# HGRN2 pairs of a hybrid trunk: the forward state scan placed among the backward gate work

## The chip, the cores and the metric

One Trainium2 chip, all eight cores. Each core runs the same program on its own tokens and its own copy of the weights; nothing passes between the cores. The metric is device time in microseconds of the slowest core, for one whole inference step (two layers).

## What is computed

Each core holds 1024 tokens of width 1024 (cores 0 to 3: four prompt sequences of 256 tokens each; cores 4 to 7: one latent sequence of 1024). A layer is: adaLN modulation, LayerNorm, one input projection that feeds Fourier mixing, six bidirectional retention heads and six bidirectional HGRN2 heads, an output projection with residual and LayerNorm, and a SwiGLU FFN with residual and LayerNorm. The change touches HGRN2 alone, per head and direction:

```
log_f = logaddexp(log(lb), log1p(-lb) + log_sigmoid(f_logit));   k = (1 - lb) * sigmoid(-f_logit)
b = cumsum(log_f) within a chunk
inter = (q * exp(b)) @ S                                  # S: 64 x 64 state of the head
A[i, j] = sum_d q[i, d] k[j, d] exp(b[i, d] - b[j, d])    # j <= i
o = inter + A @ v
S = exp(b_last) * S + (k * exp(b_last - b))^T @ v         # one update per chunk, in order
```

The backward direction is the same on the flipped sequence, with its own gate logits. The final states of both directions are outputs (a state per prompt sequence, so the scan also stores its state at each 256 tokens).

## The kernel before

Activations lie transposed in SBUF: features on the 128 partitions, 1024 tokens along the free dimension. Everything is written by hand as a list of operations `P.op(engine, ..., reads, writes)`; each engine (TensorE = PE, ScalarE = ACT, VectorE = DVE, GpSimd = POOL, SyncE = SP) runs its own operations strictly in the order in which the list names them, and `emit` derives the semaphore waits from the `reads` and `writes` keys. A wait is also put between two operations of the same engine when one depends on the other (PE alone is excepted), and that counts for a buffer that is written again as well as for a result that is read.

Per layer there are three retention pairs (line 706 on) and then three HGRN2 pairs (line 769 on), a pair being two heads of 64 that share the partitions. An HGRN2 pair does, in this order:

1. gate, value and query projections for the pair (PE, results through ACT);
2. for `d` = 0 (forward), then `d` = 1 (backward), the gate preprocessing in two halves of 512 tokens: forget projections and Sigmoid (L797, ACT); k (L800, DVE); Ln (L804, ACT); the chunk-wise cumulative sum (L807, DVE); for `d` = 1 two subtractions each (L813, L815, DVE); Relu, Exp, Exp (L818, L820, L822, ACT); then the products that make decay columns, queries and keys (L828 to L839, DVE); last, eight transposes of the keys (L673, PE) and their copies (L843, ACT);
3. `gla_pair`: the state scan over chunks of 32 tokens, in 16 steps that alternate between the directions (forward from tile 0 up, backward from tile 7 down); then for eight tiles scores and outputs; then `finish_pair` (RMS norm and gating).

A step of the scan treats one tile of 128 tokens, four chunks, in one direction: one matmul of the keys with the block-spread values into a PSUM bank `PU` (L481), one masked product of that bank into the scratch `um`, a half of tile T1 (L484, DVE, 512 columns), and four state updates one after another (L514, DVE, 128 columns; each needs the state that the one before it wrote). After each update ACT copies the state to bf16 for the output matmuls (L523). The states go round in `sst`, four slots per direction and four more for the states that are stored (L518, SP). The start states of the two directions are loaded at the head of `gla_pair` (L471, SP) and copied (L472, ACT). In retention the same function runs with one chunk per tile (L489, L492).

The scratch tiles T0 to T4 are shared: T1 is k in step 2 and `um` in step 3, T0 is the gate values in step 2 and the output sum in step 3. Weights come through a ring that GpSimd's DMA queue fills ahead.

Of the kernel before, what the change touches and what calls it, by code (L numbers as in the profile page):

```python
# [10 lines left out]
ALU = mybir.AluOpType  # L11
# [144 lines left out]
def K2(name):  # L156
    return [name + "_0", name + "_1"]


def build_program(stop=None):  # L160
# [28 lines left out]
    with st:  # L189
# [41 lines left out]
        def tt(i):  # L231
            return t32[:, i, :]
# [229 lines left out]
        def gla_pair(l, p, csz, qq, kkh, ks, masks, s0_d, os_d, mcol_off, gate_b, kind):  # L462
# [4 lines left out]
            cur = {}  # L467
            um = tt(1)
            for d in range(2):
                g0 = 0 if d == 0 else G - 1  # L470
                P.op("sp", lambda e, d=d: e.dma_start(out=sst[:, d, 1, :], in_=s0_d[l, d, p]), writes=["S%d_1" % d], dma="s0_%d" % d)  # L471
                P.op("act", lambda e, d=d, g0=g0: e.activation(out=sbfall[:, d, g0, :], in_=sst[:, d, 1, :], func=AF.Copy),  # L472
                     reads=["S%d_1" % d], writes=["SBA%d_%d" % (d, g0 // n)])
                cur[d] = 1
            for s in range(8):
                for d in range(2):
                    t = s if d == 0 else 7 - s
                    hk = "_%d" % (t // 4)
                    ub = (s * 2 + d) % 2
                    if csz == 32:  # L480
                        P.op("pe", lambda e, d=d, t=t, ub=ub: e.matmul(PU[ub][:], lhsT=pool[:, ks[d], t * 128:(t + 1) * 128],  # L481
                                                                       rhs=vblk[:, t, :, :].rearrange("p a b -> p (a b)"), start=True, stop=True),
                             reads=["B%d%s" % (ks[d], hk), "vblk"], writes=["PU%d" % ub])
                        P.op("dve", lambda e, ub=ub: e.tensor_tensor(out=um[:, ub * 512:(ub + 1) * 512].rearrange("p (c v) -> p c v", c=4),  # L484
                                                                     in0=PU[ub][:].rearrange("p (c v) -> p c v", c=4),
                                                                     in1=ctab[:, C_BM:C_BM + 128].unsqueeze(1).to_broadcast([128, 4, 128]), op=ALU.mult),
                             reads=["PU%d" % ub, "ctab"], writes=["T1_%d" % ub])
                    else:
                        P.op("pe", lambda e, d=d, t=t, ub=ub: e.matmul(PU[ub][:, 0:128], lhsT=pool[:, ks[d], t * 128:(t + 1) * 128],  # L489
                                                                       rhs=vbuf[:, t, :], start=True, stop=True),  # L490
                             reads=["B%d%s" % (ks[d], hk), "vbuf"], writes=["PU%d" % ub])
                        P.op("dve", lambda e, ub=ub: e.tensor_tensor(out=um[:, ub * 512:ub * 512 + 128], in0=PU[ub][:, 0:128],  # L492
                                                                     in1=ctab[:, C_BM:C_BM + 128], op=ALU.mult),
                             reads=["PU%d" % ub, "ctab"], writes=["T1_%d" % ub])
                    order = range(n) if d == 0 else range(n - 1, -1, -1)
                    for c in order:
                        g = t * n + c
                        si = cur[d]
                        if d == 0:
                            fin = ((g + 1) % cps == 0)  # L500
                            seq = (g + 1) // cps - 1
                            nxt_boundary = fin and (g != G - 1)
                            last = (g == G - 1)
                            gn = g + 1
                        else:
                            fin = (g % cps == 0)
                            seq = g // cps
                            nxt_boundary = fin and (g != 0)
                            last = (g == 0)
                            gn = g - 1  # L510
                        ni = (4 + seq) if fin else ((si + 1) % 4 if si < 4 else 0)
                        dcol = dmt[:, mcol_off, d, g:g + 1]
                        ucol = um[:, ub * 512 + c * 128:ub * 512 + (c + 1) * 128] if csz == 32 else um[:, ub * 512:ub * 512 + 128]
                        P.op("dve", lambda e, d=d, si=si, ni=ni, dcol=dcol, ucol=ucol: e.scalar_tensor_tensor(  # L514
                                out=sst[:, d, ni, :], in0=sst[:, d, si, :], scalar=dcol, in1=ucol, op0=ALU.mult, op1=ALU.add),
                             reads=["S%d_%d" % (d, si), "dmt%d" % mcol_off, "T1_%d" % ub], writes=["S%d_%d" % (d, ni)])
                        if fin:
                            P.op("sp", lambda e, d=d, ni=ni, seq=seq: e.dma_start(out=os_d[l, d, seq, p], in_=sst[:, d, ni, :]),  # L518
                                 reads=["S%d_%d" % (d, ni)], writes=["os_%s_%d_%d_%d_%d" % (kind, l, d, seq, p)],
                                 dma="os%d_%d" % (d, ni))  # L520
                        if not last:
                            mk = C_MB if nxt_boundary else C_MB + 1
                            P.op("act", lambda e, d=d, ni=ni, gn=gn, mk=mk: e.activation(out=sbfall[:, d, gn, :], in_=sst[:, d, ni, :],  # L523
                                                                                      func=AF.Identity, scale=ctab[:, mk:mk + 1]),
                                 reads=["S%d_%d" % (d, ni), "ctab"], writes=["SBA%d_%d" % (d, gn // n)])
                        cur[d] = ni
# [49 lines left out]
        for l in range(DEPTH):  # L576
# [105 lines left out]
            def ret_tables(p_, par):  # L682
# [14 lines left out]
                for d in range(2):  # L697
                    cidx = l * 6 + d * 3 + p_
                    P.op("act", lambda e, d=d: e.activation(out=dect[:, par, 4 + d, :], in_=PT5f[:, d * 128:(d + 1) * 128], func=AF.Copy),
                         reads=["PT5"], writes=["dect%d_%d" % (par, 4 + d)])  # L700
                    P.op("dve", lambda e, d=d, cidx=cidx: e.tensor_tensor(out=dmt[:, par, d, 0:8], in0=misc[:, 40 + cidx:41 + cidx].to_broadcast([128, 8]),
                                                                         in1=ctab[:, (C_MRF if d == 0 else C_MRB):(C_MRF if d == 0 else C_MRB) + 8], op=ALU.mult),
                         reads=["misc_D", "ctab"], writes=["dmt%d" % par])
# [65 lines left out]
            for p in range(3):  # L769
# [5 lines left out]
                dpar = (p + 1) % 2  # L775
                for tb in range(2):
                    fm_proj2(ws, 640, 512, tb, GBK[tb][0], GBK[tb][1])
                    P.op("act", lambda e, tb=tb: e.activation(out=pool[:, gate_b, tb * 512:(tb + 1) * 512], in_=GBK[tb][0], func=AF.Silu),
                         reads=[GBK[tb][1]], writes=["B%d_%d" % (gate_b, tb)])
# [6 lines left out]
                for d in range(2):  # L786
# [8 lines left out]
                    for tb in range(2):  # L795
                        fm_proj(ws, 640, 128 * (1 + d), tb, 2 + tb)
                        P.op("act", lambda e, tb=tb: e.activation(out=sig[:, HS[tb]], in_=PB[2 + tb][:], func=AF.Sigmoid),  # L797
                             reads=["PB%d" % (2 + tb)], writes=["T0_%d" % tb])
                    for tb in range(2):
                        P.op("dve", lambda e, tb=tb, lbm1c=lbm1c, omlc=omlc: e.tensor_scalar(out=kf[:, HS[tb]], in0=sig[:, HS[tb]], scalar1=lbm1c, scalar2=omlc,  # L800
                                                                                           op0=ALU.mult, op1=ALU.add),
                             reads=["T0_%d" % tb, "misc_lbm1", "misc_oml"], writes=["T1_%d" % tb])
                    for tb in range(2):
                        P.op("act", lambda e, tb=tb, omlc=omlc, lbc=lbc: e.activation(out=sig[:, HS[tb]], in_=sig[:, HS[tb]], func=AF.Ln, scale=omlc, bias=lbc),  # L804
                             reads=["T0_%d" % tb, "misc_oml", "misc_lb"], writes=["T0_%d" % tb])
                    for tb in range(2):
                        P.op("dve", lambda e, tb=tb: e.tensor_tensor_scan(out=bb[:, HS[tb]], data0=ctab[:, C_SEG:C_SEG + 512], data1=sig[:, HS[tb]], initial=0.0,  # L807
                                                                         op0=ALU.mult, op1=ALU.add),
                             reads=["T0_%d" % tb, "ctab"], writes=["T3_%d" % tb])
                    if d == 1:  # L810
                        for tb in range(2):
# [4 lines left out]
                                 reads=["T3_%d" % tb, "T0_%d" % tb], writes=["T3_%d" % tb])  # L816
                    for tb in range(2):
# [6 lines left out]
                    for tb in range(2):  # L824
                        e3 = sig[:, HS[tb]].rearrange("p (c s) -> p c s", s=32)
# [4 lines left out]
                             reads=["T0_%d" % tb, "ctab"], writes=["dmt%d" % dpar])  # L830
# [14 lines left out]
                    ks_transposes(kb, ks, evac_h)  # L845
                wdone(WI[("hg", l, p)])
                gla_pair(l, p, 32, qq, kkh, ks, (C_HMF, C_HMB), s0h_d, osh_d, dpar, gate_b, "h")
# [238 lines left out]
```

How the kernel before makes its waits and increments, by code:

```python
            def run_engine(e, eo):  # L102
                wm = {}
                def do_waits(deps):
                    need = {}
                    for d in deps:
                        if d[0] == "eng":
                            if d[1] == "pe" and e == "pe":
                                continue
                            k = ("eng", d[1])
                            v = count[(d[1], d[2])]
                        else:
                            k = ("dma", d[1])
                            v = 16 * d[2]
                        if v > need.get(k, 0):
                            need[k] = v
                    for k, v in need.items():
                        if wm.get(k, 0) >= v:
                            continue
                        wm[k] = v
                        s = sem_e[k[1]] if k[0] == "eng" else sem_d[k[1]]
                        eo.wait_ge(s, v)
                for o in per_eng[e]:
                    do_waits(o["deps"])
                    ins = o["fn"](eo)
                    if o["dma"] is not None:
                        ins.then_inc(sem_d[o["dma"]], 16)
                    elif o["signal"]:
                        ins.then_inc(sem_e[e], 1)
                if e == "sp":
                    do_waits(list(final_events) + [("dma", k, g) for k, g in dma_gen.items()])
```

## Time and profile before

| | us |
|---|---|
| runs shown | 2126.11 and 2254.32, median 2190.22 |
| the profiled execution | 2126.61 |
| its span on the slowest core (core 1) | 2125.1 (cores: 2110.9 to 2125.1) |
| busy in it: PE, DVE, ACT | 1203.8, 1030.0, 812.6 |
| mean granted PE clock, die 0 and die 1 | 0.763, 0.770 of full speed |

The span runs from the first to the last instruction of a core. The profile gives each instruction's start and duration; in a timeline, neighbouring instructions of one line are merged (x4), and in brackets stands how long the engine sat idle before and who released it. Durations are of one profiled execution.

### The profile page before, as it was taken

The page shows a single profiled execution, that of the slowest core. Times are in us where ns is not written, and L with a number is a line of the kernel's source. Part 1 is how long each engine was busy: PE and PEld are TensorE (multiplying, and loading weights), DVE is VectorE, ACT ScalarE, POOL GpSimd, SP SyncE. Part 2 cuts the span into 40 slices and gives each one's busy share as a digit, 9 for nine tenths or more (in the row PEclk, how much of TensorE's full clock was granted, in tenths as well). Part 3 has the DMA queues.
Part 4 walks back from the last instruction along what each step waited for, and adds up shares of the span by engine and source line. Part 5 has one row for each costly group of instructions (what it writes and reads, how often), then busy time and mean ns, then how long its engine had stood idle before and what let it go on. Part 6 is the DMA issues. An engine that isn't in the chain of part 4 may idle for free.

```text
span 2125.1 us, 24008 instructions; the slowest of 8 cores (2110.9 to 2125.1 us)
## 1 busy us (share of the span) xinstructions
PE 1203.8 (57%) x7058; PEld 597.8 (28%) x7058; DVE 1030.0 (48%) x1811; ACT 812.6 (38%) x1482; POOL 146.0 (7%) x158
## 2 busy tenths in 40 slices
PE   3125666525252745999923666652525264599993
PEld 2112333303030312444411333330303031244441
DVE  2050666475656575211245166656565657512125
ACT  1032433454555353111233344345455535311124
POOL 1101100000000000111010110000000000011100
PEclk9557877756575777999955787775757577799996
DMA  7955632110101111656796563211010111165642
GB/s 168 151 80 85 69 53 43 23 27 7 25 8 25 26 20 20 80 68 60 101 130 98 88 70 53 44 22 26 7 25 8 25 24 22 20 78 67 63 41 80
DMA packets 207759, 113.20 MB, mean 53 GB/s; under 512 B 105104, under 2 KB 204688, under 8 KB 206736
## 3 DMA queue, kind: packets, MB, share of 16 engines
q0 software_dynamic: 186752, 87.57, 34.1%
q1 hardware_dynamic: 20880, 24.10, 3.5%
q8 instruction: 60, 0.98, 0.2%
q14 instruction: 67, 0.55, 0.1%
HBM read 188.72 MB, written 10.49 MB: 94 GB/s over the span
## 4 chain that ended last, share of the span: by engine, by line
PE 47%; DVE 22%; issue 11%; DMA 10%; ACT 9%; DVEq 1%; ACTq 0%; POOL 0%; SPq 0%; POOLq 0%
PE PB L892 7%; PE PB L906 7%; PE PB L888 7%; DMA wring<-w_mod 6%; PE PB L446 5%; DVE sst L514 5%; DVE t L484 3%; DVE t L428 3%; PE PB L865 3%; DMA wring<-w_in 2%; PE PB L458 2%; PE PB L727 2%; PE PB L554 2%; PE PB L393 2%; PE PB L390 2%
## 5 line engine op out<-in xcount | busy, mean ns | idle before, releaser
L523 ACT ACTIVATE sbfall<-sst,ctab_sb 128x128 bf16<-128x128 f32 x456 | 180.4, 401 | 118.6 <-DVE sst L514 95.7
L514 DVE SCALAR_TENSOR_TENSOR sst<-sst,dmt,t 128x128 f32<-128x128 f32 x480 | 168.8, 352 | 74.9 <-DVE sst L514 28.7
L888 PE MATMUL PB<-pool,wring 128*128 128x512 bf16 x704 | 171.9, 384 | 45.4 <-ACT pool L432 45.4
L897 DVE TENSOR_TENSOR pool<-PB,sgtb 128x512 bf16<-128x512 f32 x88 | 60.9, 692 | 248.2 <-PE PB L892 245.1
L892 PE MATMUL PB<-pool,wring 128*128 128x512 bf16 x704 | 169.3, 384 | 0.0
L446 PE MATMUL PB<-pool,wring 128*128 128x512 bf16 x576 | 150.2, 418 | 18.2 <-DMA wring<-w_in 17.3
L906 PE MATMUL PB<-pool,wring 128*128 128x512 bf16 x704 | 152.3, 379 | 0.0
L481 PE MATMUL PU<-vblk,pool 128*128 128x512 bf16 x96 | 55.5, 591 | 164.9 <-DVE t L484 150.0
L896 ACT ACTIVATE sgtb<-PB 128x512 bf16<-128x512 f32 x88 | 52.6, 597 | 246.1 <-PE PB L888 239.7
L855 DVE SCALAR_TENSOR_TENSOR xT<-xT,t 128x512 f32<-128x512 f32 x64 | 44.3, 692 | 168.6 <-ACT t L853 168.6
L673 PE MATMUL PT<-identb,pool 128*128 128x128 bf16 x144 | 18.5, 283 | 189.1 <-DVE dmt L828 135.2
L386 ACT ACTIVATE pool<-xT 128x1024 bf16<-128x1024 f32 x64 | 66.1, 1052 | 131.0 <-PE PB L390 129.2
L853 ACT ACTIVATE t<-PB,modt 128x512 f32<-128x512 f32 x64 | 44.0, 687 | 174.7 <-PE PB L906 133.6
L888 PEld LDWEIGHTS PB<-pool,wring 128*128 128x128 bf16 x704 | 69.0, 98 | 134.5 <-issue 53.5
L390 PE MATMUL PB<-pool,onesD 128*128 128x512 bf16 x128 | 57.3, 447 | 65.9 <-ACT pool L386 64.3
L892 PEld LDWEIGHTS PB<-pool,wring 128*128 128x128 bf16 x704 | 69.6, 99 | 84.9 <-issue 3.7
L906 PEld LDWEIGHTS PB<-pool,wring 128*128 128x128 bf16 x704 | 68.9, 98 | 83.1
L446 PEld LDWEIGHTS PB<-pool,wring 128*128 128x128 bf16 x576 | 60.2, 107 | 98.6 <-issue 47.3
L582 PE MATMUL PB<-scb,wring 128*128 128x1 bf16 x768 | 23.1, 165 | 113.7 <-DMA wring<-w_mod 113.4
L430 DVE TENSOR_TENSOR t<-t 128x1024 f32<-128x1024 f32 x64 | 78.4, 1226 | 10.2 <-ACT t L411 4.4
L387 DVE TENSOR_TENSOR pool<-xT 128x1024 bf16<-128x1024 f32 x64 | 76.1, 1223 | 12.2 <-PE PB L393 12.0
L458 PE MATMUL PB<-wring,pool 128*128 128x128 bf16 (+1 forms) x512 | 52.9, 266 | 49.6 <-ACT pool L432 48.6
(161 smaller groups left out, 2117.6 us busy)
## 6 DMA issues: line engine op xcount, KB each, us to landing
wring<-w_mod POOLq DMA_DIRECT2D x24, 1024.0 KB, 18.1
wring<-w_in POOLq DMA_DIRECT2D x54, 256.0 KB, 4.6
wring<-w_gate POOLq DMA_DIRECT2D x22, 512.0 KB, 5.9
wring<-w_up POOLq DMA_DIRECT2D x22, 512.0 KB, 8.0
wring<-w_down POOLq DMA_DIRECT2D x16, 704.0 KB, 8.2
wring<-dftL POOLq DMA_DIRECT2D x8, 1024.0 KB, 12.8
t<-rope SPq DMA_DIRECT2D x6, 1024.0 KB, 4.9
t<-x SPq DMA_DIRECT2D x8, 512.0 KB, 7.1
```

Of the source, the lines that this page charges most:

```text
L386: P.op("act", lambda e, ch=ch, xb=xb: e.activation(out=xb, in_=ch, func=AF.Copy), reads=ck, writes=K2("B%d" % tmpb[0]))
L387: P.op("dve", lambda e, ch=ch, xq=xq: e.tensor_tensor(out=xq, in0=ch, in1=ch, op=ALU.mult), reads=ck, writes=K2("B%d" % tmpb[1]))
L390: P.op("pe", lambda e, tb=tb, xb=xb, ci=ci: e.matmul(PB[tb][:], lhsT=ones_ap, rhs=xb[:, tb * 512:(tb + 1) * 512], start=(ci == 0), stop=(c ...
L428: P.op("dve", lambda e, k=k, tmp=tmp: e.tensor_tensor(out=tmp, in0=xT[:, k, :], in1=mean, op=ALU.subtract), reads=XK(k) + K2("T0"), writes ...
L430: P.op("dve", lambda e, tmp=tmp: e.tensor_tensor(out=tmp, in0=tmp, in1=rstd, op=ALU.mult), reads=K2("T%d" % tq) + K2("T1"), writes=K2("T%d ...
L446: P.op("pe", lambda e, k=k: e.matmul(PB[bank][:], lhsT=wsl(ws, k * n_ + c0, k * n_ + c0 + 128), rhs=pool[:, HB[k], tb * 512:(tb + 1) * 512 ...
L458: P.op("pe", lambda e, k=k: e.matmul(out_ap, lhsT=pool[:, HB[k], t * 128:(t + 1) * 128], rhs=wsl(ws, k * n + c0, k * n + c0 + ncols), star ...
L514: P.op("dve", lambda e, d=d, si=si, ni=ni, dcol=dcol, ucol=ucol: e.scalar_tensor_tensor(out=sst[:, d, ni, :], in0=sst[:, d, si, :], scalar ...
L523: P.op("act", lambda e, d=d, ni=ni, gn=gn, mk=mk: e.activation(out=sbfall[:, d, gn, :], in_=sst[:, d, ni, :], func=AF.Identity, scale=ctab ...
L888: P.op("pe", lambda e, k=k, wsg=wsg, jj=jj, n=n, sl=sl, bg=bg: e.matmul(PB[bg][:], lhsT=wsl(wsg, k * n + jj * 128, k * n + (jj + 1) * 128) ...
L892: P.op("pe", lambda e, k=k, wsu=wsu, jj=jj, n=n, sl=sl, bu=bu: e.matmul(PB[bu][:], lhsT=wsl(wsu, k * n + jj * 128, k * n + (jj + 1) * 128) ...
L906: P.op("pe", lambda e, ws=ws, j=j, tb=tb, bank=bank: e.matmul(PB[bank][:], lhsT=wsl(ws, j * 128, (j + 1) * 128), rhs=pool[:, AB[j], tb * 5 ...
```

## The change

The scan becomes a generator per direction, `chain_gen`, which yields after its start-state load and after each of its eight steps. In an HGRN2 pair the forward generator is made when the forward keys are ready, and then `hook()` advances it by one step at seven places of the backward gate preprocessing (behind Sigmoid, k, Ln, the cumulative sum and the subtractions, and ahead of each half of the products) and by up to two behind the backward transposes. `gla_pair` then runs what is left: the backward generator. The retention pairs still call `gla_pair` without generators and so alternate the two as before. `um` leaves T1 for two bf16 tiles of the pool (28 and 29, read as f32), one per direction; the PSUM bank is chosen by direction (`PU[d]`); and the dependency key of the decay columns is split by direction.

```diff
+        umf = pool[:, 28:30, :].rearrange("p a b -> p (a b)").bitcast(F32)
+        def chain_gen(l, p, csz, ks, s0_d, os_d, dmi, kind, d):
+            UK = K2("B%d" % (28 + d))
+            um = umf[:, d * 512:(d + 1) * 512]
+            P.op("sp", ... dma_start(out=sst[:, d, 1, :], in_=s0_d[l, d, p]) ...)
+            P.op("act", ... activation(out=sbfall[:, d, g0, :], in_=sst[:, d, 1, :], func=AF.Copy) ...)
+            yield
+            for s_ in range(8):
+                t = s_ if d == 0 else 7 - s_
+                P.op("pe", ... matmul(PU[d][:], lhsT=pool[:, ks[d], ...], rhs=vblk[:, t, :, :] ...) ...)
+                P.op("dve", ... tensor_tensor(out=um..., in0=PU[d]..., ...), reads=["PU%d" % d, "ctab"], writes=UK)
...
+                    P.op("dve", ... scalar_tensor_tensor(out=sst[:, d, ni, :], in0=sst[:, d, si, :], scalar=dcol, in1=ucol ...)
+                yield
-            for s in range(8):
-                for d in range(2):
-                    t = s if d == 0 else 7 - s
-                    ub = (s * 2 + d) % 2
...
+            gens = chains if chains is not None else [chain_gen(l, p, csz, ks, s0_d, os_d, mcol_off, kind, d) for d in range(2)]
+            alive = list(gens)
+            while alive:
+                for g_ in list(alive):
+                    try:
+                        next(g_)
...
+                chains = [None, None]
+                def hook(nsteps=1):
+                    if chains[0] is not None:
+                        for _ in range(nsteps): ... next(chains[0]) ...
...
                         P.op("act", ... func=AF.Sigmoid) ...
+                    if d == 1:
+                        hook()
...
+                    if d == 1:
+                        hook()
...
                     ks_transposes(kb, ks, evac_h)
+                    if d == 0:
+                        chains[0] = chain_gen(l, p, 32, ks, s0h_d, osh_d, dpar, "h", 0)
+                        next(chains[0])
+                    else:
+                        hook(2)
+                        chains[1] = chain_gen(l, p, 32, ks, s0h_d, osh_d, dpar, "h", 1)
                 wdone(WI[("hg", l, p)])
-                gla_pair(l, p, 32, qq, kkh, ks, (C_HMF, C_HMB), s0h_d, osh_d, dpar, gate_b, "h")
+                gla_pair(l, p, 32, qq, kkh, ks, (C_HMF, C_HMB), s0h_d, osh_d, dpar, gate_b, "h", chains=chains)
```

The order on the engines follows. In the program of the change the lines have other numbers: L480, L483, L512, L521 and L516 are the scan's matmul, product, update, copy and store; L819, L824, L830, L835, L843 and L845, L850 to L854, L862 to L873 and L877 are the gate work that was L797, L800, L804, L807, L813 and L815, L818 to L822, L828 to L839 and L843.

DVE, backward gate work of one HGRN2 pair, before: from k to the first half's products, and, after the second half, the first steps of the scan.

```order
L800 TENSOR_SCALAR t<-t,misc 128x512 x2
L807 SCALAR_TENSOR_TENSOR t<-ctab_sb,t 128x512 x2
L813 TENSOR_TENSOR t<-t 128x512
L815 TENSOR_TENSOR t<-t 128x512
L813 TENSOR_TENSOR t<-t 128x512
L815 TENSOR_TENSOR t<-t 128x512
L828 TENSOR_TENSOR dmt<-t,ctab_sb 128x16
L831 TENSOR_TENSOR pool<-t 128x512
```

The same place with the change:

```order
L483 TENSOR_TENSOR pool<-PU,ctab_sb 128x512
L512 SCALAR_TENSOR_TENSOR sst<-sst,dmt,pool 128x128 x4
L824 TENSOR_SCALAR t<-t,misc 128x512 x2
L483 TENSOR_TENSOR pool<-PU,ctab_sb 128x512
L512 SCALAR_TENSOR_TENSOR sst<-sst,dmt,pool 128x128 x4
L483 TENSOR_TENSOR pool<-PU,ctab_sb 128x512
L512 SCALAR_TENSOR_TENSOR sst<-sst,dmt,pool 128x128 x4
L835 SCALAR_TENSOR_TENSOR t<-ctab_sb,t 128x512 x2
L483 TENSOR_TENSOR pool<-PU,ctab_sb 128x512
L512 SCALAR_TENSOR_TENSOR sst<-sst,dmt,pool 128x128 x4
L843 TENSOR_TENSOR t<-t 128x512
L845 TENSOR_TENSOR t<-t 128x512
```

Four forward steps (a product and four updates each) now stand ahead of the first subtraction; two more stand ahead of the first half's products, one ahead of the second half's, and the eighth behind them.

ACT, the same pair before, from the copies of the forward keys to the scan's first copies:

```order
L843 ACTIVATE pool<-PT 128x128 x8
L797 ACTIVATE t<-PB 128x512 x2
L804 ACTIVATE t<-t,misc 128x512 x2
L818 ACTIVATE t<-t,misc 128x512
L820 ACTIVATE t<-t,misc 128x512
L822 ACTIVATE t<-t,misc 128x512
```

With the change:

```order
L877 ACTIVATE pool<-PT 128x128 x8
L472 ACTIVATE sbfall<-sst 128x128
L819 ACTIVATE t<-PB 128x512 x2
L521 ACTIVATE sbfall<-sst,ctab_sb 128x128 x8
L830 ACTIVATE t<-t,misc 128x512 x2
L521 ACTIVATE sbfall<-sst,ctab_sb 128x128 x12
L850 ACTIVATE t<-t,misc 128x512
L852 ACTIVATE t<-t,misc 128x512
L854 ACTIVATE t<-t,misc 128x512
```

Ln (L830) now stands behind the copies of two forward steps, and Relu (L850) behind those of five.

SP's queue, before, from the last retention pair of a layer to its second HGRN2 pair (s0h: start states, osh: stored states):

```order
L518 DMA osr<-sst 128x128 x8
L471 DMA sst<-s0h 128x128 x2
L518 DMA osh<-sst 128x128 x8
L471 DMA sst<-s0h 128x128 x2
L518 DMA osh<-sst 128x128 x8
```

With the change:

```order
L516 DMA osr<-sst 128x128 x8
L471 DMA sst<-s0h 128x128
L516 DMA osh<-sst 128x128 x4
L471 DMA sst<-s0h 128x128
L516 DMA osh<-sst 128x128 x4
```

The start-state load of the backward direction has moved behind the four stores of the forward direction.

## Rows read from the trace of the kernel before

**Rows 1.** The page: busy time, share of the span and instructions of each engine
```profile
PE 1203.8 (57%) x7058; PEld 597.8 (28%) x7058; DVE 1030.0 (48%) x1811; ACT 812.6 (38%) x1482; POOL 146.0 (7%) x158
```

**Rows 2.** Stretches: the scans of the six pairs (second pair, sum); start:end, length, busy
```profile
554.69:596.88 42.19, 9.63 (x23) 2.31 (x23) 32.29 (x81) 26.27 (x71) 0.00 (x0) 0.50 0.04 11
...
sum 255.11, PE 57.74 PEld 13.88 DVE 193.84 ACT 158.54 POOL 0.00; mean PE 9.62 PEld 2.31 DVE 32.31 ACT 26.42 POOL 0.00
```

**Rows 3.** Stretches: backward gate work on DVE in the six pairs, columns as rows 2
```profile
537.80:553.42 15.62, 0.59 (x4) 0.35 (x4) 13.05 (x20) 7.18 (x10) 0.87 (x1) 0.64 0.44 67
...
sum 93.83, PE 3.96 PEld 2.09 DVE 77.47 ACT 43.35 POOL 7.17; mean PE 0.66 PEld 0.35 DVE 12.91 ACT 7.22 POOL 1.20
```

**Rows 4.** Timeline of DVE, second pair of layer 0; start, duration, [idle before]
```profile
518.62 1.03 DVE L800 TENSOR_SCALAR t<-t,misc 128x512 f32<-128x512 f32 x2 [4.70 <-ACT t L797]
...
537.80 1.35 DVE L800 TENSOR_SCALAR t<-t,misc 128x512 f32<-128x512 f32 x2 [6.05 <-ACT t L797]
540.69 2.34 DVE L807 TENSOR_TENSOR_SCAN t<-ctab_sb,t 128x512 f32<-128x512 f32 x2 [1.54 <-ACT t L804]
542.95 0.67 DVE L813 TENSOR_TENSOR t<-t 128x512 f32<-128x512 f32 x1
...
546.14 0.18 DVE L828 TENSOR_TENSOR dmt<-t,ctab_sb 128x16 f32<-128x16 f32 x1 [0.33 <-ACT t L820]
...
549.75 0.17 DVE L828 TENSOR_TENSOR dmt<-t,ctab_sb 128x16 f32<-128x16 f32 x1
...
552.73 0.69 DVE L839 TENSOR_TENSOR pool<-t 128x512 bf16<-128x512 f32 x1
554.69 0.69 DVE L484 TENSOR_TENSOR t<-PU,ctab_sb 128x512 f32<-128x512 f32 x1 [1.26 <-PE PU L481]
...
557.75 0.69 DVE L484 TENSOR_TENSOR t<-PU,ctab_sb 128x512 f32<-128x512 f32 x1 [0.19 <-PE PU L481]
...
562.68 0.35 DVE L514 SCALAR_TENSOR_TENSOR sst<-sst,dmt,t 128x128 f32<-128x128 f32 x1 [0.17 <-DVE sst L514]
562.95 0.68 DVE L484 TENSOR_TENSOR t<-PU,ctab_sb 128x512 f32<-128x512 f32 x1
...
596.53 0.35 DVE L514 SCALAR_TENSOR_TENSOR sst<-sst,dmt,t 128x128 f32<-128x128 f32 x1 [0.17 <-DVE sst L514]
```

**Rows 5.** Timeline of ACT, the same pair
```profile
538.48 1.28 ACT L804 ACT_TABLE_LOAD   x1 [0.30 <-DVE t L800]
539.77 1.52 ACT L804 ACTIVATE t<-t,misc 128x512 f32<-128x512 f32 x2
544.50 0.72 ACT L818 ACTIVATE t<-t,misc 128x512 f32<-128x512 f32 x1 [3.21 <-DVE t L815]
...
546.56 0.71 ACT L818 ACTIVATE t<-t,misc 128x512 f32<-128x512 f32 x1
...
554.25 2.66 ACT L843 ACTIVATE pool<-PT 128x128 bf16<-128x128 bf16 x8 [5.56 <-PE PT L673]
...
596.51 0.40 ACT L523 ACTIVATE sbfall<-sst,ctab_sb 128x128 bf16<-128x128 f32 x1 [0.15 <-DVE sst L514]
```

**Rows 6.** Timeline of PE, the same pair
```profile
532.28 5.17 PE L446 MATMUL PB<-pool,wring 128*128 128x512 bf16 x16
...
553.95 0.63 PE L481 MATMUL PU<-vblk,pool 128*128 128x512 bf16 x1
```

**Rows 7.** SP's issues of this pair's stretch; landing times of start-state loads
```profile
L518 SPq DMA_DIRECT2D osh<-sst x8: 332/332/344, 563.1 to 597.0; - x8
L471 SPq DMA_DIRECT2D sst<-s0h x2: 381/382/383, 597.4 to 597.9; - x2
...
sst<-s0h SPq DMA_DIRECT2D x12, 64.0 KB, 2.0
...
DMA to landing us min/median/max: 2.5/3.1/3.6
...
DMA to landing us min/median/max: 1.8/4.2/6.3
```

More of the change, by code:

```diff
@@ L463, in gla_pair @@
+        def gla_pair(l, p, csz, qq, kkh, ks, masks, s0_d, os_d, mcol_off, gate_b, kind, chains=None):
             n = 128 // csz
@@ L466, in gla_pair @@
             oacc = tt(0)
-            cur = {}
-            um = tt(1)
-            for d in range(2):
[L470 to L474, printed above, removed]
@@ L475, in gla_pair @@
-            for s in range(8):
-                for d in range(2):
-                    t = s if d == 0 else 7 - s
-                    hk = "_%d" % (t // 4)
-                    ub = (s * 2 + d) % 2
[L480 to L526, printed above, removed]
@@ L527, in gla_pair @@
+            gens = chains if chains is not None else [chain_gen(l, p, csz, ks, s0_d, os_d, mcol_off, kind, d) for d in range(2)]
[4 more added lines that the diff above has]
+                        next(g_)
+                    except StopIteration:
+                        alive.remove(g_)
             SCB = [[PS4, PB[3]], [PB[2], PU[0]]]
@@ L702, in ret_tables @@
                                                                          in1=ctab[:, (C_MRF if d == 0 else C_MRB):(C_MRF if d == 0 else C_MRB) + 8], op=ALU.mult),
-                         reads=["misc_D", "ctab"], writes=["dmt%d" % par])
+                         reads=["misc_D", "ctab"], writes=["dmt%d_%d" % (par, d)])
             ret_tables(0, 0)
@@ L775, in build_program @@
                 dpar = (p + 1) % 2
+                chains = [None, None]
+                def hook(nsteps=1):
+                    if chains[0] is not None:
+                        for _ in range(nsteps):
+                            try:
+                                next(chains[0])
+                            except StopIteration:
+                                break
                 for tb in range(2):
@@ L805, in build_program @@
                              reads=["T0_%d" % tb, "misc_oml", "misc_lb"], writes=["T0_%d" % tb])
+                    if d == 1:
+                        hook()
                     for tb in range(2):
@@ L809, in build_program @@
                              reads=["T0_%d" % tb, "ctab"], writes=["T3_%d" % tb])
+                    if d == 1:
+                        hook()
                     if d == 1:
@@ L816, in build_program @@
                                  reads=["T3_%d" % tb, "T0_%d" % tb], writes=["T3_%d" % tb])
+                    if d == 1:
+                        hook()
                     for tb in range(2):
@@ L824, in build_program @@
                     for tb in range(2):
+                        if d == 1:
+                            hook()
                         e3 = sig[:, HS[tb]].rearrange("p (c s) -> p c s", s=32)
@@ L829, in build_program @@
                                                                                           in1=ctab[:, moff:moff + 16], op=ALU.mult),
-                             reads=["T0_%d" % tb, "ctab"], writes=["dmt%d" % dpar])
+                             reads=["T0_%d" % tb, "ctab"], writes=["dmt%d_%d" % (dpar, d)])
                         P.op("dve", lambda e, d=d, tb=tb: e.tensor_tensor(out=pool[:, qq[d], HS[tb]], in0=qf[:, HS[tb]], in1=sig[:, HS[tb]], op=ALU.mult),
@@ L845, in build_program @@
                     ks_transposes(kb, ks, evac_h)
+                    if d == 0:
+                        chains[0] = chain_gen(l, p, 32, ks, s0h_d, osh_d, dpar, "h", 0)
+                        next(chains[0])
+                    else:
+                        hook(2)
+                        chains[1] = chain_gen(l, p, 32, ks, s0h_d, osh_d, dpar, "h", 1)
                 wdone(WI[("hg", l, p)])
-                gla_pair(l, p, 32, qq, kkh, ks, (C_HMF, C_HMB), s0h_d, osh_d, dpar, gate_b, "h")
+                gla_pair(l, p, 32, qq, kkh, ks, (C_HMF, C_HMB), s0h_d, osh_d, dpar, gate_b, "h", chains=chains)
                 finish_pair("hg", gate_b, 5 + p)
```

54 lines of the change are left out of this document (53 added, 1 removed).

## The prediction

> **What bounds the kernel now.** I read the page first: no engine is busy for more than 57% of the span [rows 1], so the answer lies in the stage that the change touches, not in a share. That stage is the HGRN2 pair, of which there are six (three per layer). Next I read the VectorE (DVE) timeline of the second pair of layer 0 [rows 4]. Its order is: gate preprocessing of the forward direction; a gap of 6.05 us until the first L800 of the backward direction at 537.80; the backward gate work, whose last L839 ends at 552.73 + 0.69 = 553.42; then the state scan, 16 steps (8 tiles in each direction) from 554.69 to 596.53 + 0.35 = 596.88. Nothing else runs on DVE during the scan, and the scores and outputs come after it, so all this lies in a row and its end sets the end of the pair.
>
> The table by stretches says how full DVE is. The scan of this pair lasts 42.19 us with DVE busy for 32.29; all six last 255.11 us [rows 2]. One step is so 42.19 / 16 = 2.64 us: one L484 and four dependent L514. The backward gate work lasts 15.62 us with DVE busy for 13.05, and over the six pairs 93.83 with 77.47 busy [rows 3]. **This is the row that decides the case**: where eight forward steps are to be hidden, DVE is idle for 16.4 us in all six pairs together, 2.7 per pair, and the steps themselves need DVE. The waits that a step can fill are 1.54 us before the scan operation L807 (for ScalarE's Ln) and 0.33 before the first L828 [rows 4]. The 6.05 us gap ahead is not open to them: the first moved L481 stands on TensorE (PE) behind the backward projections, which run until 532.28 + 5.17 = 537.45 [rows 6], about when L800 starts anyway.
>
> **The change, part by part.** It adds no arithmetic: the 16 L484, the 64 L514 and their copies L523 of a pair remain. It moves the eight forward steps ahead of or between the backward gate operations, on DVE and, with their copies, on ScalarE (ACT); it leaves the eight backward steps alone at the end; it gives each direction one product buffer and moves the buffer off T1; and it moves the start-state loads in SP's queue. In the retention pairs the two directions still alternate, each with its own buffer as before; I cost them at nothing. The buffer's new place costs nothing either: the last readers of those two tiles (the swapped weights) are done before a scan starts.
>
> Two prices come first. *A product behind its own direction's last update.* In the scan of before, L484 starts 0.27 us after the L514 ahead of it (562.68 to 562.95): it writes the other half of the buffer. With one buffer per direction it must wait until that L514 has ended, if the same direction has the step before. The nearest row is an L514 behind an L514, which starts 0.17 after the end, that is 0.52 after the start (596.53 carries this 0.17) [rows 4]. So such a step costs 0.52 - 0.27 = 0.25 more, 2.89 in all; from below the price is 0. There are nine a pair: the third and sixth forward step and the last seven backward ones as waits between neighbours of one direction. The Trainium skill has a rule against this price (VectorE: DVE Perf Modes, section "The DRAIN you can't avoid"): the next operation does not start before the pipe is empty anyway, and a semaphore between two of them costs nothing extra. The trace disagrees as far as it can: an independent successor starts 0.27 us after an L514, a waiting one 0.52. By the rule the nine waits would be free; by the row they are 2.25 us a pair.
>
> *The backward start state.* Before, both loads of a pair stand in SP's queue ahead of its eight state stores, and go out at 597.4, a whole pair early [rows 7]. Now the backward load stands behind the forward direction's four stores, the last of which waits for the forward chain's last L514. From the end of that L514 to the landing: 0.1 us to the store (596.9 to 597.0), 0.4 from the store to the load behind it (597.0 to 597.4), 2.0 to land (the median of 12), and 0.1 to the waiting instruction: 2.6. What is queued behind is the first backward L514 on DVE, and all of DVE behind it.
>
> Now the second pair laid out by queue order, on the clock of before. A step takes 2.64 until the next operation and its last L514 ends 0.08 after that.
> - Step 1: last projection ends 537.45, plus L481 to L484 (553.95 to 554.69, 0.74) [rows 4, 6]: 538.19 to 540.83.
> - The two L800 with their inputs there: 1.03 less 0.08 overlap [rows 4]: to 541.78.
> - Steps 2 and 3: 2.89 and 2.64, to 547.31. Meanwhile Ln waits on ACT behind step 2's copies: its last L514 ends 544.50, a copy comes 0.15 later and takes 0.40, the table load 1.28, the first Ln about 0.76 (half of 1.52) [rows 5]: 547.1. So step 3 hides Ln, with 0.2 to spare; uncovered it would cost the 2.04 us of load and first Ln.
> - Two L807: 2.26 (540.69 to 542.95): 549.57. Step 4: 552.21. The four L813 and L815: 542.95 to 545.81 (546.14 less 0.33), less 0.08: 554.99.
> - Steps 5 and 6: 2.89 and 2.64, to 560.52. Relu and both Exp stand on ACT behind step 5's copies: 554.99 + 2.72 + 0.55 = 558.26, plus 2.06 for half a tile (544.50 to 546.56) [rows 5]: 560.32. Step 6 just hides them; uncovered they would cost 2.06.
> - First half of the products, 546.14 to 549.75, 3.61: 564.13. Step 7: 566.77. Second half, 549.75 to 553.42: ends 570.44.
> - Step 8: its L481 stands behind the transposes on PE, as the first one did before (553.42 to 554.69, 1.27): 571.71, last L514 ends 574.43.
> - Backward step 1: its L484 could start at 574.77 (the eight L843 start 0.83 after the last L839, take 2.66 [rows 5], and the first L484 that needs them came 0.84 later before), its L514 0.86 (0.69 and 0.17) later, at 575.63; the state is there at 574.43 + 2.6 = 577.03. A new wait of 1.4.
> - The rest of that step 2.64 - 0.86 + 0.25 = 2.03, six steps of 2.89, and 2.72 for the last: 599.12.
>
> Before: 596.88. So the pair gets 2.24 us longer, not shorter. What is saved (1.54, 0.33, and some stall at the scan's start) is less than 2.25 for the nine waits plus 1.4 for the state, with 0.4 for a later start. Six pairs: 13.4 us. What follows a pair (scores, outputs, norms) keeps its order. The profiled execution took 2126.6 us, so I get 2126.6 + 13.4 = **2140 us**. That own time is beside the lower of the two times shown (2126.11), not the median of 2190.22, which lies between that and a run of 2254.32; I forecast for runs like the profiled one.
>
> **The rivals.**
> *The forward chain is hidden.* In full it would take half the scan off, 255.11 / 2 = 127.6: 1999 us. Against it: the steps need 16 us of DVE per pair, and DVE has 2.6 idle in this place. Even if all that and the 6.05 gap were filled, 8.6 us a pair or 52 in all, it would be 2075. Chance 0.05.
> *The waits cost nothing.* If the nine waits are free, 13.4 - 6 x 2.25 = -0.1: 2126.5 us. For it: some L514 follow each other without a full 0.17 gap. Against it: the 0.17 of rows 4. Steps in company of other DVE work could also be shorter than 2.64; by 0.1 each, 2122. Chance 0.22. The Trainium skill's rule named above would lead here.
> *Slower by more: the state load lands late.* Loads on this line landed in 1.8 to 6.3 us [rows 7]. At 6.3 each pair loses another 4.3: 26 us more, 2166. It passes 2% when the landing takes over 6.9 us (2.0 plus a sixth of 42.5 - 13.4). Against it: the HGRN2 loads have a median of 2.0. Chance 0.08.
>
> **How the numbers follow.** The forecast has 0.62; 0.03 is left for ACT's two thin covers failing, 4.1 us a pair, 2165. Two per cent, about what a measurement of this kernel can tell from no change, is 42.5 us, 2084 to 2169. Over it to the fast side lie most of the first rival, 0.04; to the slow side half of the load's chance and a little of ACT's, 0.05. Within: 0.91. The range takes in the free waits with short steps below (2115) and, above, the forecast with landings of 3.6 [rows 7] (9.6 us more) and one cover gone (2.06 x 6 = 12.4): 2162.
>
> **What would show it.** In the profile after: the stretch from the first moved product to the last L839 (now L873) about 32.3 us a pair, with DVE nearly full; the gap before it still about 6; a DVE wait for the state load of 1 to 2 us in each pair; a wait of 0.17 on its own last update before each lone backward product; and no table loads on ACT (1.28 each) but those ahead of Sigmoid and Ln. A gap before L800 that shrinks, or a scan tail under 22 us, would make me wrong to the fast side; long waits of Ln or L807 to the slow side.

## The result and the profile after

The changed kernel takes 2136.99 us (median of ten runs), 0.45% more than the kernel before (2127.55, median of eight): the ratio is 1.0045, with a 95% interval of 1.0033 to 1.0056. Some executions of most kernels here are some per cent longer, at a lower granted clock on a die, as the 2254.32 shown at the start; all ratios, and the times of the experiments below, are of the other executions. So the time lies 3 us below the 2140 that was forecast, inside the range, and on the slow side of before. The interval is only 0.12% wide to either side, so this is a slowdown, if a small one.

The busy time of the engines is that of before (DVE 1031.4 us, [rows 1]: 1030.0). What changed is who waits for whom. Waits of DVE in the whole span, after (us in total, times, longest):

```profile
DVE pool L483 <- PE PU L480: 45.7, 18, 6.2
...
DVE t L824 <- ACT t L819: 28.3, 6, 5.1
...
DVE t L835 <- ACT t L830: 11.1, 6, 1.9
...
DVE pool L483 <- DVE sst L512: 8.7, 46, 0.5
...
DVE sst L512 <- DMA sst<-s0h: 7.8, 6, 1.4
...
DVE dmt L862 <- ACT t L852: 3.7, 6, 0.6
```

and four of the kernel before, for the same operations:

```profile
DVE t L800 <- ACT t L797: 65.8, 13, 6.2
...
DVE t L807 <- ACT t L804: 20.2, 12, 1.9
...
DVE t L484 <- PE PU L481: 8.9, 11, 1.6
...
DVE dmt L828 <- ACT t L820: 6.0, 12, 0.6
```

The cumulative sum (L835, before L807) waits for Ln in the six forward passes only: the backward six, 9.1 us, are filled. So are the backward waits for Exp (L862, before L828): six are left of twelve. Against that stand two waits that were not there: a product behind its own direction's last update, 8.7 us, and the backward start state, 7.8 us. The drop from 65.8 to 28.3 is none: the backward gap is now in front of a scan product (L483 waits for its matmul 45.7 us, L484 did so for 8.9), as the timeline shows. DVE after, second pair of layer 0 (start, duration, idle before):

```profile
540.94 0.69 DVE L483 TENSOR_TENSOR pool<-PU,ctab_sb 128x512 f32<-128x512 f32 x1 [5.76 <-PE PU L480]
...
547.30 0.69 DVE L483 TENSOR_TENSOR pool<-PU,ctab_sb 128x512 f32<-128x512 f32 x1
...
549.92 2.34 DVE L835 TENSOR_TENSOR_SCAN t<-ctab_sb,t 128x512 f32<-128x512 f32 x2
...
572.46 0.69 DVE L873 TENSOR_TENSOR pool<-t 128x512 bf16<-128x512 f32 x1
574.42 0.69 DVE L483 TENSOR_TENSOR pool<-PU,ctab_sb 128x512 f32<-128x512 f32 x1 [1.26 <-PE PU L480]
...
577.75 0.69 DVE L483 TENSOR_TENSOR pool<-PU,ctab_sb 128x512 f32<-128x512 f32 x1 [0.68 <-PE PU L480]
579.58 1.26 DVE L512 SCALAR_TENSOR_TENSOR sst<-sst,dmt,pool 128x128 f32<-128x128 f32 x3 [1.14 <-DMA sst<-s0h]
...
581.54 0.69 DVE L483 TENSOR_TENSOR pool<-PU,ctab_sb 128x512 f32<-128x512 f32 x1 [0.17 <-DVE sst L512]
...
601.20 0.35 DVE L512 SCALAR_TENSOR_TENSOR sst<-sst,dmt,pool 128x128 f32<-128x128 f32 x1 [0.17 <-DVE sst L512]
```

The reader is to see four things. The gap ahead (5.76, [rows 4]: 6.05) is where it was. L835 has no wait in its brackets. The first lone backward update waits 1.14 for its start state, behind a product that itself waited 0.68. And the lone chain carries a 0.17 at its products, where [rows 4] has none (562.95).

To see where the 9.6 us lie I cut every pair into five stretches, read from the DVE timelines of all eight cores and averaged over the six pairs, for two profiled executions of before and of after and one of each experiment. "Front" runs from the end of the pair before to the last forward gate product, "gap" to the next DVE operation, "gate" to the last backward gate product, "scan" to the last update, "outputs" to the pair's end.

| us per pair | front | gap | gate | scan | outputs | pair |
|---|---|---|---|---|---|---|
| before | 26.40 | 6.12 | 15.76 | 43.83 | 16.19 | 108.31 |
| before, again | 26.46 | 6.09 | 15.69 | 43.53 | 15.82 | 107.59 |
| after | 27.23 | 6.04 | 32.17 | 28.50 | 15.95 | 109.89 |
| after, again | 27.25 | 5.96 | 31.99 | 28.48 | 15.97 | 109.66 |
| early state | 26.40 | 6.31 | 32.07 | 27.15 | 15.95 | 107.87 |
| two buffers | 26.48 | 6.12 | 31.99 | 26.92 | 15.82 | 107.32 |
| both | 27.11 | 6.19 | 31.89 | 25.34 | 16.01 | 106.55 |
| before, one buffer | 26.90 | 6.09 | 15.71 | 47.12 | 15.93 | 111.75 |

The three middle stretches, the ones that the change rewrites, got 1.07 us longer per pair (66.57 against 65.51 as means of two executions); the front, which it doesn't touch, got 0.81 longer. Six times the two are 11 us, the timed runs say 7 to 12. Two executions of one kernel differ by 0.3 to 0.4 us in the sum of the three, so smaller differences in this table mean little.

### The profile page after: what moved, and what is told of

Read it like the earlier page. It is cut to its first block, busy times and chain, and to the rows that moved or that the text cites. A ratio compares the mean times of both kernels' runs of the same rounds, so it can differ in the third digit from the quotient of the medians.

```text
span 2136.0 us, 24072 instructions; the slowest of 8 cores (2122.2 to 2136.0 us)
## 1 busy us (share of the span) xinstructions
PE 1199.7 (56%) x7058; PEld 603.1 (28%) x7058; DVE 1031.4 (48%) x1811; ACT 810.3 (38%) x1482; POOL 145.9 (7%) x158
## 4 chain that ended last, share of the span: by engine, by line
PE 46%; DVE 23%; DMA 11%; issue 10%; ACT 9%; DVEq 1%; ACTq 0%; SPq 0%; POOL 0%; POOLq 0%
PE PB L932 7%; PE PB L946 7%; PE PB L928 7%; DMA wring<-w_mod 6%; DVE sst L512 5%; PE PB L446 5%; DVE t L428 3%; PE PB L905 3%; DVE pool L483 3%; DMA wring<-w_in 2%; PE PB L458 2%; PE PB L740 2%; PE PB L567 2%; PE PB L393 2%; PE PB L390 2%
## 5 line engine op out<-in xcount | busy, mean ns | idle before, releaser
L521 ACT ACTIVATE sbfall<-sst,ctab_sb 128x128 bf16<-128x128 f32 x456 | 179.2, 400 | 149.5 <-DVE sst L512 124.0
L512 DVE SCALAR_TENSOR_TENSOR sst<-sst,dmt,pool 128x128 f32<-128x128 f32 x480 | 168.7, 351 | 79.4 <-DVE sst L512 21.4
L480 PE MATMUL PU<-vblk,pool 128*128 128x512 bf16 x96 | 53.4, 556 | 217.4 <-DVE pool L483 202.3
L483 DVE TENSOR_TENSOR pool<-PU,ctab_sb 128x512 f32<-128x512 f32 x96 | 66.0, 688 | 55.2 <-PE PU L480 45.7
L480 PEld LDWEIGHTS PU<-vblk,pool 128*128 128x128 bf16 x96 | 10.1, 106 | 257.1 <-issue 256.4
```

The costliest lines, as they stand in the source:

```text
L483: P.op("dve", lambda e: e.tensor_tensor(out=um.rearrange("p (c v) -> p c v", c=4), in0=PU[d][:].rearrange("p (c v) -> p c v", c=4), in1=ct ...
L512: P.op("dve", lambda e, si=si, ni=ni, dcol=dcol, ucol=ucol: e.scalar_tensor_tensor(out=sst[:, d, ni, :], in0=sst[:, d, si, :], scalar=dcol ...
L521: P.op("act", lambda e, ni=ni, gn=gn, mk=mk: e.activation(out=sbfall[:, d, gn, :], in_=sst[:, d, ni, :], func=AF.Identity, scale=ctab[:, m ...
```

## The experiments

**The two new waits, each taken away.** The first run loads the backward state with the forward one:

```diff
                     if d == 0:
                         chains[0] = chain_gen(l, p, 32, ks, s0h_d, osh_d, dpar, "h", 0)
                         next(chains[0])
+                        chains[1] = chain_gen(l, p, 32, ks, s0h_d, osh_d, dpar, "h", 1)
+                        next(chains[1])
                     else:
                         hook(2)
-                        chains[1] = chain_gen(l, p, 32, ks, s0h_d, osh_d, dpar, "h", 1)
```

> The changed kernel with one edit: the backward start state is loaded and copied together with the forward one, ahead of the four forward stores in SP's queue. Theory (the late load is an exposed wait at the head of the lone backward chain, 1.14 us in the second pair's timeline, 7.8 us over the six): the wait goes, six pairs get about 1.0 us shorter each, 2137 - 6 = 2131 us, ratio to before about 1.0017. Rival (the wait is a cover: the first backward product or its keys come as late, so another wait takes its place): 2137 us, ratio 1.0045.

Measured: 2128.8 us, ratio 0.9996 (0.9986 to 1.0006), 0.5% below the changed kernel, more than expected. DVE has no wait for a start state any more. By the table the scan got 1.34 us shorter and the gap 0.31 longer (why is not shown), so gap, gate and scan lost 1.04 us a pair, the 1.0 of the theory; another 0.8 came from the front. The load's place in the queue is thus a real price.

The second gives each direction two product buffers:

```diff
-        umf = pool[:, 28:30, :].rearrange("p a b -> p (a b)").bitcast(F32)
+        umf = pool[:, 26:30, :].rearrange("p a b -> p (a b)").bitcast(F32)
...
-            UK = K2("B%d" % (28 + d))
-            um = umf[:, d * 512:(d + 1) * 512]
...
+                ui = 2 * d + s_ % 2
+                UK = K2("B%d" % (26 + ui))
+                um = umf[:, ui * 512:(ui + 1) * 512]
```

> The changed kernel with one edit: each direction has two product buffers that it uses in turn (four tiles instead of two), so a product no longer waits for the update before it. Theory (each of the nine neighbours of one direction costs 0.25 us): 9 x 0.25 x 6 = 13.5 us less, 2137 - 13.5 = 2123.5 us, ratio to before about 0.998. Rival (a wait between two operations of one engine costs nothing, because the next operation would not start earlier anyway): 2137 us, ratio 1.0045.

Measured: 2123.8 us, ratio 0.9967 (0.9947 to 0.9986). The wait of a product for an update is gone from DVE's waits. Gate and scan together got 1.66 us shorter per pair; over nine waits that is 0.18 us each, so the theory holds in kind and was too high in size. Of the rest, 0.8 us a pair came again from the front.

> Both edits together, the early load and two buffers per direction. Theory: the two prices add, 2137 - 6 - 13.5 = 2117.5 us, ratio to before 0.995; that is, without its two new waits the interleaving gains about 10 us, 1.7 a pair, which is what the filled waits of Ln and Exp are worth. Rival (the interleaving itself costs something on ScalarE or TensorE, beyond these two waits): not below before, ratio 1.000 or more.

Measured: 2119.15 us, ratio 0.9950 (0.9937 to 0.9963). Without its two waits the interleaving gains half a per cent: gap, gate and scan take 63.42 us instead of 65.51, 2.1 less per pair. This is what the filled waits are worth here. The changed kernel's 1.07 us more is so 3.15 for the two new waits (66.57 less 63.42) less 2.1 for the filled ones. Against the run with the early load alone, the second buffers took 1.98 us off gate and scan, 0.22 for each wait.

**The disputed wait alone**, in the kernel before, where nothing is interleaved:

```diff
                     ub = (s * 2 + d) % 2
+                    uo = 0 if csz == 32 else ub
...
-                             reads=["PU%d" % ub, "ctab"], writes=["T1_%d" % ub])
+                             reads=["PU%d" % ub, "ctab"], writes=["T1_%d" % uo])
```

> The kernel before with one edit: in the HGRN2 pairs both directions write their products to one and the same half of the scratch tile, so that each of the 15 products behind another step waits for the last update of that step. This measures the disputed wait alone, without any interleaving. Theory (0.25 us each): 15 x 0.25 x 6 = 22.5 us more, 2127.5 + 22.5 = 2150 us, ratio 1.0106. Rival (such a wait costs nothing): 2127.5 us, ratio 1.000.

Measured: 2148.5 us, ratio 1.0105 (1.0074 to 1.0136). Of the 90 products that could wait, 75 do in its DVE waits; and one in the timeline:

```profile
DVE t L485 <- DVE sst L515: 13.0, 75, 0.2
```

```profile
576.60 0.69 DVE L485 TENSOR_TENSOR t<-PU,ctab_sb 128x512 f32<-128x512 f32 x1 [0.17 <-DVE sst L515]
```

The scan is 47.12 us instead of 43.68 (mean of the two executions of before), 3.44 for 15 waits, 0.23 each. The rival that a wait between two operations of one engine is free does not hold for these operations: three comparisons give 0.18, 0.22 and 0.23 us. The rule of the Trainium skill named in the prediction (VectorE: DVE Perf Modes, section "The DRAIN you can't avoid"), which rests on a chain of eight copies, is so not borne out here. The same section adds, which the prediction left out, that a next operation that is not held starts earlier; that agrees with the trace of before, where the product at 562.95 starts 0.08 us before the end of the update ahead of it ([rows 4]).

**The rest of the change without the interleaving.**

```diff
-                    if d == 0:
-                        chains[0] = chain_gen(...)
...
-                gla_pair(..., gate_b, "h", chains=chains)
+                gla_pair(..., gate_b, "h")
```

> The changed kernel without the interleaving: no step is moved among the gate work, both directions' generators run alternately at the end as before. What is left of the change is the product buffers in their new place, the bank and buffer chosen by direction, and the split key of the decay columns. Theory (these parts cost nothing, the interleaving makes the whole difference): 2127.5 us, ratio 1.000. Rival (the new place of the buffers or the generators' order costs some of the 9.6 us): 2130 us or more, ratio 1.0015 or above.

Measured: 2128.3 us, ratio 1.0001 (0.9990 to 1.0013). New place, bank and key of the buffers cost nothing that shows; the interleaving is the whole difference. Bank and buffer are in fact chosen as before: there `ub`, which is `(s * 2 + d) % 2`, always equals `d`. What made the new wait is only that steps of one direction now follow each other.

**ScalarE's order.** Two hooks moved so that only ACT's order changes:

```diff
-                    if d == 1:
-                        hook()
                     for tb in range(2):
                         P.op("act", ... func=AF.Ln, ...)
...
+                    if d == 1:
+                        hook()
```

and the same with Relu and Exp.

> The changed kernel with another order on ScalarE alone: the copies of the second forward step stand behind Ln instead of ahead of it, those of the fifth behind Relu and Exp; VectorE's order is the same. Theory (the forward step that stands between covers Ln, Relu and Exp, so their being late costs nothing): no change from 2137 us, within 3 us, ratio 1.003 to 1.006. Rival (the copies ahead of them hold VectorE up): faster, up to 4 us a pair, 2113 us, ratio 0.993. Another way: updates wait for state slots whose copies are now late: slower than 2140.

Measured: 2137.4 us, ratio 1.0050 (1.0037 to 1.0064), which is that of the changed kernel within the intervals. Nothing is won on balance by letting Ln, Relu and Exp go first. That the forward steps did cover them, thin as the covers were, the changed kernel's waits show directly: DVE waits for Ln and Exp six times each, in the forward passes. Gate is 32.40 us against 32.08, and updates now wait more for late copies:

```profile
DVE sst L512 <- ACT sbfall L521: 10.4, 40, 0.8
```

where the changed kernel without this edit has

```profile
DVE sst L512 <- ACT sbfall L521: 6.7, 37, 0.5
```

**The gap that the interleaving could not reach.** In the kernel before, the backward projections, Sigmoid, k and Ln are put ahead of the forward transposes; `gate_head(d)` holds these four, unchanged:

```diff
                 for d in range(2):
+                    if d == 0:
+                        gate_head(0)
...
+                    if d == 0:
+                        gate_head(1)
                     ks_transposes(kb, ks, evac_h)
```

> The kernel before with one other edit instead of the interleaving: the backward forget projections, Sigmoid, k and Ln stand ahead of the forward key transposes and copies, so that TensorE does them while it has nothing else and VectorE finds its input ready. Theory (the idle time of VectorE that is worth having is the gap of 6.1 us ahead of the backward gate work, which TensorE's queue order makes and which the interleaving could not reach): L800 follows the last forward product at once and the cumulative sum starts about 6 us earlier, 6 x 6.1 = 36 us less, 2091 us, ratio 0.983. Rival (ScalarE's table loads and the forward copies, now behind Ln, take the gap's place): half of it or less, 2110 us or more, ratio above 0.992.

Measured: 2094.36 us, ratio 0.9845 (0.9831 to 0.9859). DVE's timeline at the place of the gap:

```profile
526.68 0.69 DVE L848 TENSOR_TENSOR pool<-t 128x512 bf16<-128x512 f32 x1
527.29 1.00 DVE L798 TENSOR_SCALAR t<-t,misc 128x512 f32<-128x512 f32 x2
530.12 2.34 DVE L816 TENSOR_TENSOR_SCAN t<-ctab_sb,t 128x512 f32<-128x512 f32 x2 [1.83 <-ACT t L802]
```

k follows the last forward product at once; the 6.05 of [rows 4] is gone, and what is left is 1.83 for Ln. Gap and gate together take 15.57 us instead of 21.83, 6.3 less, 38 us over the six pairs; the front took 0.75 us a pair of it back (27.18 against 26.43), and 33 us are left in the runs.

**The two together**, the early gate heads and the interleaving with early state and two buffers, its forward steps only where DVE still waits (the changed kernel's hooks behind Sigmoid, k, Ln, the cumulative sum and the subtractions are gone):

```diff
+                    if d == 0:
+                        gate_head(1)
+                    if d == 1:
+                        hook()
                     ks_transposes(kb, ks, evac_h)
...
-                        hook(2)
+                        hook()
```

> The early gate heads of the run before, with the interleaving of the change made without its two waits (early state load, two buffers per direction) and with four forward steps only where VectorE still has a wait: behind Relu and Exp, between the product halves, and before and behind the backward transposes. Four forward steps are left to alternate with the backward ones. Theory (VectorE's remaining waits there are 0.3 to 1 us before the first product, 1.3 before the first scan product and 0.6 behind it, 2 to 3 us a pair): 12 to 18 us less than with early gate heads alone, about 2076 us, ratio 0.976. Rival (these waits are latencies that return elsewhere): 2091 us, ratio 0.983.

Measured: 2079.6 us, ratio 0.9771 (0.9758 to 0.9785), the fastest of all. Gap, gate and scan take 57.28 us against 59.26 with the gate heads alone, the lower end of the theory's 2 to 3 us. So forward steps in DVE's waits were worth about 2 us a pair in either surrounding, though not the same waits.

**Front: chance or the program?** Both kernels unchanged, profiled again.

> The kernel before, profiled a second time. In the first profiles the stretch of a pair ahead of the scan stages (projections and forward gate work) took 25.4 or 27.0 to 27.7 us, and more pairs of the changed kernel had the longer one. Theory A (which of the lengths a pair gets follows from the program's timing, through the phase in which TensorE's granted clock falls): the same pairs as in the first profile have 25.4, the third, fifth and sixth. Theory B (it is chance of an execution): another pattern.

> The changed kernel, profiled a second time. Theory A: again four or five of six pairs at 26.8 or more (first profile: all but a few), so that this part of the difference, about 5 us, belongs to the change in a roundabout way. Theory B: another pattern, with a mean nearer to 26.4; then this part is chance. The scan stages (gap, backward gate work, rest of the scan) in either case 0.9 us longer per pair than before.

Measured: 2119.95 and 2131.77 us, and the same pattern. In both executions of before the third, fifth and sixth pair have fronts of 25.4 or 25.5 us, the others 27 to 28, on all eight cores; in both of after these pairs have about 27, but for the third pair on single cores (25.8 and 28.6 in one, 26.0 in the other). So the longer fronts belong to the program, as theory A has it. They are no price of the interleaving as such: with an early state or with two buffers the interleaved kernel has 26.40 and 26.48, as before, with both 27.11; and the kernel with early gate heads, where nothing is interleaved, has 27.18.

## Why the prediction was right, and where it was wrong

- **The deciding reading held.** DVE is nearly full where the forward steps were put ([rows 3]), and the gap ahead was not open to them: it is 6.0 us after and was 6.1 before. The stretch from the first moved product to the last gate product was to be 32.3 us and is 32.1.
- **The product's wait held in kind, with 0.18 to 0.23 us instead of 0.25.** At some products, as at 547.30, it is shorter than 0.17, as is the wait between some updates; 46 of the 54 stand among the waits above. The rival that the waits are free, given 0.22, is refuted by three comparisons.
- **The late state held.** From the last forward update to the first backward one 2.6 us were forecast, and 2.52 passed (577.06 to 579.58). Landing late, the slow rival, did not happen: the median landing was 1.8 us, and the longest of DVE's six waits for it 1.4.

```profile
sst<-s0h SPq DMA_DIRECT2D x12, 64.0 KB, 1.8
```

- **ACT's covers held**: no backward pass waits for Ln or Exp in the lists above. No table load came in: Sigmoid's and Ln's are 12 each as before.
- **The stage's sum was too high.** 2.24 us per pair were forecast, 1.07 came. The terms: the first step starts 0.5 us earlier than laid out (the first product comes 0.32 after the last projection's end, not 0.74: the matmul between took 0.38 instead of the 0.63 of [rows 6], and began 0.17 before that end); the gate stretch grew by 16.36 instead of 16.63; the scan fell by 15.19 instead of 14.78, in part because the second pair, with 42.19, was below the mean of the six, 42.52 ([rows 2]). Inside these two stretches the nine waits, put at 2.25 us, measured 1.66 to 1.98.

```profile
535.70 4.92 PE L446 MATMUL PB<-pool,wring 128*128 128x512 bf16 x16
540.45 0.38 PE L480 MATMUL PU<-vblk,pool 128*128 128x512 bf16 x1
```

- **The step that failed is "What follows a pair ... keeps its order", taken as: it keeps its time.** The sum has no term for it. The front of the pairs got 0.81 us longer, 4.9 us in all, about half of the slowdown; the traces put this on the second half of the value projections at a lower granted clock (last section), and why that half fell there stays open. The total came out close by luck, because these 4.9 us and the 7 us that the sum of the stage had too much cancel in part; it is less well founded than its 3 us of error look.
- **The sentence on 2% failed too.** It took 2% as what a measurement of this kernel can tell from no change and put 0.91 on "within". That resolution was assumed and read from no row; the interval of 1.0033 to 1.0056 tells 0.45% from nothing. The forecast of +0.6% was so a forecast of a slowdown that can be measured, and the chances should have said so.

## What to carry to other kernels

Before moving work into the gaps of an in-order engine, read how much idle time the engine has in exactly that place, and which of it the moved work can reach; here it was 2.7 us a pair against 16 us of work. A chain that loses its partner also loses what the partner hid: give it a second buffer, and move the loads that stood ahead of it. The large gap had to be closed from the other side, by starting earlier what DVE was waiting for.

## What the runs showed of the hardware

The length of a pair's front has two levels, which differ by where TensorE's granted clock is low. The traces of eleven executions (two each of before and after, one of each experiment but the one without the interleaving; eight cores, six pairs each) hold 528 fronts. In 145 of them the second half of the value projections took 1.95 us, and the front 25.4 to 26.0; in the other 383 that half took 3.1 to 3.6, and the front 26.7 to 28.6. No front lies between. The third pair of layer 0, before (stretch, length, busy of PE, PEld, DVE, ACT, POOL, then the granted clock):

```profile
607.00:610.00 3.00, 3.00 (x9) 1.06 (x7) 0.25 (x1) 2.47 (x4) 0.00 (x0) 0.52 0.02 5
610.00:613.00 3.00, 3.00 (x27) 1.79 (x26) 2.20 (x2) 0.61 (x1) 0.00 (x0) 0.92 0.00 0
613.00:617.00 4.00, 2.59 (x47) 2.45 (x45) 0.00 (x0) 2.24 (x4) 0.00 (x0) 1.00 0.00 0
```

and after:

```profile
612.00:615.00 3.00, 3.00 (x16) 1.35 (x15) 0.00 (x0) 2.51 (x4) 0.00 (x0) 1.00 0.03 8
615.00:618.00 3.00, 2.35 (x35) 1.94 (x33) 2.45 (x2) 0.24 (x1) 0.00 (x0) 1.00 0.00 0
618.00:622.00 4.00, 1.23 (x12) 1.26 (x13) 0.00 (x0) 2.62 (x4) 0.00 (x0) 0.78 0.00 0
622.00:627.00 5.00, 5.00 (x37) 3.35 (x36) 1.68 (x4) 2.34 (x4) 0.00 (x0) 0.83 0.00 0
```

Before, the clock is at 0.52, close to the lower level of 1.2 GHz, during the first projections, and back at 1.00 (2.4 GHz) for the value projections. After, it stays at 1.00 through the first projections and is low for the second half of the value projections. The matmuls of the norm ahead of the first projections (L393), and the second half (L458), before:

```profile
606.47 0.59 PE L393 MATMUL PB<-pool,bd 128*128 128x512 bf16 x2 [1.98 <-DVE pool L387]
...
615.40 1.95 PE L458 MATMUL PU<-wring,pool 128*128 128x128 bf16 x32 [1.41 <-ACT vbuf L647]
```

and after:

```profile
611.51 0.59 PE L393 MATMUL PB<-pool,bd 128*128 128x512 bf16 x2 [1.93 <-DVE pool L387]
...
620.77 3.30 PE L458 MATMUL PU<-wring,pool 128*128 128x128 bf16 x32 [3.42 <-ACT vbuf L660]
```

The second half waits for a copy of ACT in both, and starts 3.09 and 3.14 us after the end of the pair before (612.31 and 617.63). So slow first projections only shorten that wait, while a slow second half lengthens the front by what it takes longer, 1.35 us. What the engine did before the clock fell does not tell the two apart: PE sat idle about as long ahead of the norm's matmuls in both (1.98 and 1.93 us), and the clock was low behind them in one alone; in the other it fell in a stretch in which PE was busy for 1.23 of 4 us. That the same pairs show the same level in two executions is shown; how the few us by which the scan shifted turn into the one or the other level is not, and no run here tried it.
